# The experts' results are added into the residual on the chip by one-hot products, in place of a scatter to memory and a reload

**Profiler page.** The page is one execution under the profiler, slowest core; times in us unless marked ns, Lnnn a source line. Parts: engine busy times, 40 slices in busy tenths (PEclk is TensorE's granted clock), DMA queues, the critical chain, the costliest instruction groups (busy, mean ns, idle before and its releaser), DMA issues. The chain is left out here.

```text
span 3398.9 us, 49119 instructions
## 1 busy us (share of the span) xinstructions
PE 3040.0 (89%) x19327; PEld 2222.8 (65%) x19327; DVE 1646.4 (48%) x2636; ACT 1212.3 (36%) x2082; POOL 364.7 (11%) x366
## 2 busy tenths in 40 slices
PE   7999999999688887788788598898999999889999
PEld 6777888878533333333333385688998685879997
DVE  6872566763521000000000466658883366568873
ACT  4673666762200000000000334434443335435442
POOL 0000332210000000000000000121220000302210
PEclk9999999999889999999999799899999998899999
DMA  5322222224689999999999530023333320023332
GB/s 136 87 78 82 75 69 69 74 75 138 270 343 429 429 429 429 429 429 430 429 429 419 174 87 13 5 76 87 101 112 118 74 66 13 5 86 102 113 106 93
DMA packets 361317, 612.66 MB, mean 180 GB/s; under 512 B 73952, under 2 KB 308224, under 8 KB 336384
## 3 DMA queue, kind: packets, MB, share of 16 engines
q1 hardware_dynamic: 351152, 598.72, 48.0%
q0 software_dynamic: 9216, 8.42, 0.7%
q10 hardware_dynamic: 720, 2.36, 0.2%
HBM read 605.23 MB, written 23.07 MB: 185 GB/s over the span
## 5 line engine op out<-in xcount | busy, mean ns | idle before, releaser
L1902 PE MATMUL ex_up<-ex_W,ex_XT 128*64 128x512 f32 x1024 | 262.2, 670 | 86.3 <-DMA ex_W<-in_w_expert_up_dram 86.3
L1945 DVE TENSOR_TENSOR ex_hid<-ex_sg,ex_up 128x512 f32<-128x512 f32 x32 | 22.0, 688 | 584.7 <-PE ex_up L1902 584.7
L1902 PE MATMUL ex_gp<-ex_W,ex_XT 128*64 128x512 f32 x1024 | 234.4, 611 | 47.8 <-DMA ex_W<-in_w_expert_gate_dram 46.2
L1902 PEld LDWEIGHTS ex_up<-ex_W,ex_XT 128*64 128x64 f32 x1024 | 92.9, 153 | 254.9 <-issue 254.9
L1931 PE MATMUL ex_yp<-ex_W,ex_hT 128*64 128x512 f32 x1024 | 226.8, 594 | 30.7 <-ACT ex_hT L1963 17.9
L1902 PEld LDWEIGHTS ex_gp<-ex_W,ex_XT 128*64 128x64 f32 x1024 | 86.3, 140 | 194.6 <-issue 192.8
L327 PE MATMUL ff_bk<-ff_hc_p,f_hi 128*128 128x256 f32 x704 | 198.5, 282 | 10.8 <-DVE f_lo L3683 5.0
L278 DVE TENSOR_TENSOR b_lo<-b_raw,b_hi 128x1024 fp32r<-128x1024 f32 (+1 forms) x121 | 147.8, 1228 | 109.5 <-ACT b_hi L269 109.2
L328 PE MATMUL ff_bk<-ff_hc_p,f_hi 128*128 128x256 f32 x704 | 197.4, 280 | 0.0
L329 PE MATMUL ff_bk<-ff_hc_p,f_lo 128*128 128x256 f32 x704 | 197.2, 280 | 0.0
L1931 PEld LDWEIGHTS ex_yp<-ex_W,ex_hT 128*64 128x64 f32 x1024 | 84.7, 137 | 150.7 <-issue 150.7
(11 more groups left out here) (665 smaller groups left out, 7958.0 us busy)
## 6 DMA issues: line engine op xcount, KB each, us to landing
ex_W<-in_w_expert_up_dram SPq DMA_DIRECT2D x64, 2048.0 KB, 37.3
ex_W<-in_w_expert_down_dram SPq DMA_DIRECT2D x64, 2048.0 KB, 38.4
ex_W<-in_w_expert_gate_dram SPq DMA_DIRECT2D x64, 2048.0 KB, 37.4
b_raw<-in_w_in_dram SPq DMA_DIRECT2D x88, 512.0 KB, 3.7
f_raw<-in_w_gate_up_dram SPq DMA_DIRECT2D x66, 512.0 KB, 4.6
f_raw<-in_w_down_dram SPq DMA_DIRECT2D x44, 512.0 KB, 3.8
gw_raw<-in_w_gate_up_dram SPq DMA_DIRECT2D x22, 512.0 KB, 3.7
m_raw<-in_w_in_dram SPq DMA_DIRECT2D x20, 512.0 KB, 3.9
```

The lines of the kernel that those rows point to most:

```text
L1902: ins = pe.matmul(ps[part[e], :], XT[b][:, q, part[e]], row_view(slots[e], KD)[:, q, :], start=(q == 0), stop=(q == KD - 1))
L1945: v.tensor_tensor(hid[:], sg[:], u_ps[:], ALU.mult).then_inc(hid_ready, 1)
```

**Old kernel.**

| | before |
|---|---|
| time, median of 3 | 3393.01 us (3392.23 to 3397.52) |
| span of the profiled execution | 3398.9 us |
| busy: PE, DVE, ACT, POOL | 3040.0, 1646.4, 1212.3, 364.7 us |
| gate, up and down products, records | 1024 each, 32 of each for a pair |
| turning x, turning hid, in one pair | 1.16 and 0.65 us |
| one copy or product of 128x512 on DVE (L2071, L1945) | 691 and 688 ns |
| scatters in the experts' stage (L2016) | one for each pair, about 1.0 us of POOL each |

**Task.**

```python
h   = rms_norm(x) ; proj = h @ w_in             # one block: attention and scan branches,
x   = x + merged @ w_out                        # merged into the residual x (512 x 1024)
h2  = rms_norm(x)
# 64 experts, the top 2 of one group of 8 for each of 512 tokens: 1024 assignments
hid = silu(xblk @ w_gate[e]) * (xblk @ w_up[e])   # w_gate, w_up: 1024 x 512 per expert
yb  = hid @ w_down[e]                             # w_down: 512 x 1024 per expert
out = zeros(512, 1024).at[buf_tok].add(yb * buf_w[:, None])
x   = x + out ; x = rms_norm(x)
# then two layers of a second kind (mixers and a feed-forward), which start with an rms_norm of x
```

**Change tried.** The residual x stays where it is. For each pair, VectorE makes a 128 x 512 matrix S of zeros and ones (slot by token), the result is weighed and split into a high and a low fp32r part (ScalarE and VectorE), and TensorE multiplies S by both parts: eight placements of 128 tokens x 512 columns, two products each. VectorE adds each placement from PSUM to x. The placements of pair p are interleaved with the gate and up products of pair p+1; those of the last pair stand alone. They alternate over two banks, one of them the bank in which hid is turned. The routing stage also makes the list of shares, and the combine stage loses its joins. The tenth place of the ring becomes a place of its own, loaded in the merge stage; a constant table of 128 columns goes, tables of angles are made at pairs 8 to 11 over another constant (which is loaded again), and the dynamic DMA scratch is set to 1024.

```diff
                 W.load_until(sp, base + 4)
+                ring.load(sp, ring.FREE)
                 sp.wait_ge(turned, 2 * KD)
...
+ROPES_FROM = 8
...
-                sp.dma_start(x_rows, k.x[:]).then_inc(x_stored, 16)
                 sp.wait_ge(lg_done, NT)
                 ring.load_over_h(sp)
                 sp.wait_ge(turned, 2 * NT)
                 sp.wait_ge(rows_stored, 16 * NT)
                 ring.load_over_rows(sp)
-                sp.wait_ge(h_ready, NT)
-                sp.wait_ge(x_stored, 16)
-                sp.wait_ge(gathered[0], 16)
-                ring.load_over_x(sp)
...
+                pe.wait_ge(shares_in, 1)
+                for a in range(A):
+                    ins = pe.matmul(acc[2][:, P:P + NPAIR], place_r[:, a, :].bitcast(F32), in_pair[:, a, :], start=(a == 0), stop=(a == A - 1))
+                ins.then_inc(shares_ready, 1)
...
+                v.tensor_tensor(in_pair, in_pair, per(weights[:].rearrange("p c t -> p (c t)"), NPAIR), ALU.mult).then_inc(shares_in, 1)
...
-    SIZE, OWN, OVER_H = 10, 6, 2
-    OVER_ROWS, OVER_X = SIZE - 2, SIZE - 1
+    SIZE, OWN, OVER_H = 10, 7, 2
+    OVER_ROWS, FREE = SIZE - 1, 6
...
-        XT, Y = dbl("XT", [P, KD, P]), dbl("Y", [P, D])
+        XT = dbl("XT", [P, KD, P])
+        Yhi, Ylo = (k.sb(f"ex_Y{part}", [P, D], F32R, ctx) for part in ("hi", "lo"))
...
+        S = k.sb("ex_S", [P, T], F32R, ctx)
...
+        j_ps = [k.banks(ctx, 1, "ex_jp")[0], h_ps]
...
+        def place(pe, p, s, t):
+            if t == 0:
+                pe.wait_ge(y_lo, p * 2 + (s + 1))
+            if s == 0 and t == 0:
+                pe.wait_ge(s_ready, p + 1)
+            u = 4 * s + t
+            if not isinstance(p, int) or p * 8 + u >= 2:
+                pe.wait_ge(j_taken, p * 8 + (u - 1))
+            out = j_ps[t % 2]
+            pe.matmul(out[:], S[:, t * P:(t + 1) * P], Yhi[:, s * 512:(s + 1) * 512], start=True, stop=False)
+            pe.matmul(out[:], S[:, t * P:(t + 1) * P], Ylo[:, s * 512:(s + 1) * 512], start=False, stop=True).then_inc(j_done, 1)
+
+        def product(pe, ps, b, slots, counts, places):
             for e in range(GR):
                 pe.wait_ge(loaded[slots[e]], counts[e])
             for q in range(KD):
                 for e in range(GR):
                     ins = pe.matmul(ps[part[e], :], XT[b][:, q, part[e]], row_view(slots[e], KD)[:, q, :], start=(q == 0), stop=(q == KD - 1))
+                if q % 2 and q < KD - 1 and places is not None:
+                    place(pe, *places, q // 2)
             return ins
 
-        def gate(pe, p, b, at):
+        def gate(pe, p, b, at, places=None):
             pe.wait_ge(xt_taken, p + 1)
             if not isinstance(p, int) or p >= 1:
                 pe.wait_ge(silu_done, p)
-            product(pe, g_ps, b, *at(0)).then_inc(g_ready, 1)
-
-        def up(pe, p, b, at):
+            product(pe, g_ps, b, *at(0), places).then_inc(g_ready, 1)
+            if places is not None:
+                place(pe, *places, NT - 1)
...
+        def up(pe, p, b, at, places=None):
...
+            if not isinstance(p, int) or p >= 1:
+                pe.wait_ge(j_taken, p * 8)
...
-        def take_y(e, copy, s, taken, p, b, rnd):
-            e.wait_ge(y_ready, p + 1)
-            if not isinstance(p, int) or p >= 2:
-                e.wait_ge(scattered[b], rnd * 16)
-            copy(Y[b][:, s * 512:(s + 1) * 512], y_ps[s][:]).then_inc(taken, 1)
+            v.tensor_tensor(hid[:], hid[:], u_ps[:], ALU.mult).then_inc(hid_ready, 1)
+
+        def seat_tokens(v, p, column):
+            v.wait_ge(u_ready, p + 1)
+            for t in range(NT):
+                ins = v.tensor_scalar(S[:, t * P:(t + 1) * P], k.c("iota"), column, float(-t * P), ALU.subtract, ALU.is_equal)
+            ins.then_inc(s_ready, 1)
+
+        def weigh_hi(a, p, column):
+            for s in range(2):
+                a.wait_ge(y_ready, p * 2 + (s + 1))
+                a.activation(Yhi[:, s * 512:(s + 1) * 512], y_ps[s][:], ACT.Copy, scale=column).then_inc(y_hi, 1)
+
+        def weigh_lo(v, p, column):
+            for s in range(2):
+                at = slice(s * 512, (s + 1) * 512)
+                v.wait_ge(y_hi, p * 2 + (s + 1))
+                v.scalar_tensor_tensor(Ylo[:, at], y_ps[s][:], column, Yhi[:, at].bitcast(F32), ALU.mult, ALU.subtract).then_inc(y_lo, 1)
+
+        def add(v, p):
+            for s in range(2):
+                for t in range(NT):
+                    x = k.x[:, t, s * 512:(s + 1) * 512]
+                    v.wait_ge(j_done, p * 8 + (4 * s + t + 1))
+                    v.tensor_tensor(x, x, j_ps[t % 2][:], ALU.add).then_inc(j_taken, 1)
 
         def silu(a, p):
             a.wait_ge(g_ready, p + 1)
             if not isinstance(p, int) or p >= 1:
-                a.wait_ge(hid_ready, p)
-            a.activation(sg[:], g_ps[:], ACT.Silu).then_inc(silu_done, 1)
+                a.wait_ge(h_turned, p)
+            a.activation(hid[:], g_ps[:], ACT.Silu).then_inc(silu_done, 1)
...
-                def scatter(p):
-                    b = p % 2
-                    if p >= 2:
-                        g.wait_ge(scattered[b], p // 2 * 16)
-                    g.wait_ge(y_taken_v, p + 1)
-                    g.wait_ge(y_taken_a, p + 1)
-                    g.indirect_dma_start(y_rows, bass.IndirectOffsetOnAxis(sidx[:, p:p + 1], 0), Y[b][:], None, bounds_check=NA - 1, oob_is_err=False).then_inc(scattered[b], 16)
-
-                gather(1)
-                for p in range(PAIRS):
-                    if p + 2 < PAIRS:
-                        gather(p + 2)
-                    scatter(p)
+                for p in range(1, PAIRS):
+                    gather(p)
...
+                    gate(pe, p, p % 2, at, (p - 1, 0) if p >= 1 else None)
+                    up(pe, p, p % 2, at, (p - 1, 1) if p >= 1 else None)
                     if p + 1 < PAIRS:
                         turn_x(pe, p + 1, (p + 1) % 2, (p + 1) // 2)
                     down(pe, p, p % 2, at)
+
+                def place_all(p):
+                    for s in range(2):
+                        for t in range(NT):
+                            place(pe, p, s, t)
+
+                place_all(PAIRS - 1)
...
                 for p in range(PAIRS):
+                    if p >= 1:
+                        add(v, p - 1)
                     make_hid(v, p)
+                    seat_tokens(v, p, token[:, p:p + 1])
                     if p + 1 < PAIRS:
                         take_x(v, p + 1, (p + 1) % 2)
-                    take(p, p % 2, p // 2)
-                    if p % 2 == 0 and p // 2 < len(ropes):
-                        ropes[p // 2].angles(v)
+                    weigh_lo(v, p, share[:, p:p + 1])
+                    n, odd = divmod(p - ROPES_FROM, 2)
+                    if not odd and 0 <= n < len(ropes):
+                        ropes[n].angles(v)
+                add(v, PAIRS - 1)
...
+                    weigh_hi(a, p, share[:, p:p + 1])
...
-                def join(t):
-                    v.wait_ge(y_loaded[t], 32)
-                    for c in range(2):
-                        ins = v.scalar_tensor_tensor(k.x[:, t, :], Y[:, c, t, :], weights[:, c, t:t + 1], k.x[:, t, :], ALU.mult, ALU.add)
-                        if c == 0:
-                            v.drain()
-                    ins.then_inc(summed, 1)
...
+    nc = _bacc.Bacc("TRN2", target_bir_lowering=False, num_devices=1, dynamic_dma_scratch_size=1024)
```

More of the change, by code:

```diff
@@ L41, in shape_constants @@
     parts["ident"] = (r == c)
-    for name, hd in (("turn64", 64), ("turn32", 32)):
+    for name, hd in (("turn32", 32),):
         half = hd // 2
@@ L76, in shape_constants @@
     parts["rw_keep"] = np.broadcast_to((np.arange(T) % 64 != 0)[None, :], (P, T))
-    first = ["ident", "turn64", "neg_wide", "upto", "before", "later", "ones", "freq64", "freq64_signed", "freq32", "rank", "iota", "expert_slot", "ret_state"]
+    first = ["ident", "neg_wide", "upto", "before", "later", "ones", "freq64", "freq64_signed", "freq32", "rank", "iota", "expert_slot", "ret_state"]
     at, where = 0, {}
@@ L98, in __init__ @@
         self.sb("top", [P, nc.sbuf_top % LEVEL // 4], side="right")
+        self.consts_at = self.next_left()
         self.consts = self.sb("consts", [P, FIRST_COLS])
@@ L1463, in stage_route @@
 @stage
-def stage_route(k, norm_w, w_gr, b_gr, w_er, b_er, h2, h2_rows, x_rows, ring, X, gathered, gidx, sidx, xend, weights):
+def stage_route(k, norm_w, w_gr, b_gr, w_er, b_er, h2, h2_rows, ring, X, gathered, gidx, token, share, xend):
     nc = k.nc
@@ L1487, in stage_route @@
         place_r, pair_r = (k.sb("rt_" + n, [P, A, w], F32R, ctx) for n, w in (("is_place", P), ("is_pair", NPAIR)))
-        is_pair = pair_r[:].bitcast(F32)
-        gf, sf = t_("gf", [P, NPAIR]), t_("sf", [P, NPAIR])
+        sf, weights = t_("sf", [P, NPAIR]), t_("weights", [P, 2, NT])
```

(112 more changed lines are left out.)

79 lines of the change are left out of this document (29 added, 50 removed).

**After the run.** Change in run time: +1.1%.

The changed kernel takes 3435.83 us (median of 4, 3429.39 to 3437.98) against 3393.52 (4 runs): a ratio of 1.0114, 95% interval 1.0098 to 1.0129. It is slower, by 39 us going by the ratio and 42 us going by the medians; forecast were 11 us faster. The profiled execution has a span of 3427.6 us and is the fastest of the four.

A forecast was written before the change was run, and what follows sets the result against it. The prediction took the experts' stage as bound by its weight stream (DMA share 1.01 at 429 GB/s). Its terms, -6 + 3 - 6 - 1.5 + 0.5 = -10 us, gave 3382 us, 8 times in 10 between 3371 and 3402.

The forecast's parts named there:

- A tie, so I count two thirds of 9.5 us: Experts' stage: TensorE 29.5 us per pair against stream 29.6, so 6 of the 9.5 us from removed scattered rows counted.
- 5 us per pair for 16 products: TensorE, each pair: 16 fp32r products of 512 columns take 3.6 us, 5 allowed with the switching between shapes.
- The strongest way to the other side: Experts' stage: switching costs 0.4 us or more per placement, stage grows about 50 us, 3440 us; slower by over 0.2%: 0.16.
- TensorE's need before at 24.1 us: Experts' stage, kernel before: TensorE needs about 7.1 x 3 + 1.16 + 0.65 + 1 = 24.1 us per pair.
- The end of the stage: 2.5 us forecast: Behind the last pair's placements: the stage's end takes 2.5 us, part of 9.5 us in place of 15.3.
- scatter, reload and join take 15.3 us: Behind the last down products, kernel before: 15.3 us, to be replaced by 9.5, counted as -6 us.
- 7 forecast: Behind the last down products: eight placements alternating over two banks with DVE, about 0.85 us each, 7 us.
- its lost joins: Combine stage: held by ScalarE as much as by DVE, so dropping its joins saves 1.5 us more.
- The 0.5 us for a longer routing: Routing stage: its longer work costs 0.5 us.
- The 3 us for what lies open in the last pair: Last pair: the interleaved placements and the late hidden product lie open, costing 3 us.
- VectorE has time for the additions: Experts' stage: DVE's added eight times 0.69 us per pair fits its idle time.

**Why the prediction was wrong.**

**The main cause.** The change moves work from the DMA queues, which could not take more, to TensorE, which had room, but not enough. With 16 products more per pair of experts (eight placements of two products each, which bring a pair's result to its tokens' rows of x), interleaved in eight places with products of half the array, TensorE needs 30.10 us per pair where it needed 23.16. Before, a pair took 29.33 us on average, set by the weight stream. Over 31 pairs that is 24 of the 38 us lost up to the next layer; the other two costs are two tables that VectorE makes in the stage (13 us) and the stage's end (3.5 us more than before). That TensorE's own work sets the pair is shown from two sides: with one of the two products of each placement left out the kernel took 3394.6 us in place of 3435.8, and with all products kept but placed two at a time 3398.5 us.

**"A tie, so I count two thirds of 9.5 us": the step that failed.** I set a TensorE of 29.5 us per pair against a stream of 29.6, and counted a gain from the 4 MB of scattered rows that leave the stream. But the kernel before did not run at the stream's pace from the start: ten tiles lie loaded when the stage begins, its second to fourth pair took 23.2 us and those behind about 30, and it averaged 29.33 us. Against that my own 29.5 was already a loss of 5 us, not a gain of 6. Without the scatter the stream does allow less, 29.0 us per pair on average: the run with one product of each placement left out, where TensorE needed 28.2 us, and the run with placements in twos and without tables and loop, where it needed 28.8, both took that. So the gain was there to have, 11 us over 31 pairs, but only for a TensorE that needs less than 29 us, and it needed 30.10. No wait for weights is left in the changed stage, against 145 us before. (The saving itself was also rounded: 4.2 MB at 429 GB/s are 9.8 us.)

**The placement, mis-sized.** I allowed 5 us per pair for 16 products of 0.23 us, which is 0.17 us for each change over and back; the trace shows 0.81 us per placement, 6.4 us for the eight, and 0.5 us more because the hidden product, which VectorE makes and TensorE then turns, comes behind the last addition. The visit to the other shape costs 0.35 us each time: with the same products placed two at a time, and so half as many changes, the pair fell from 30.10 to 28.80 us. The Trainium skill, "TensorEngine Tiling (Array Packing)", section Key Properties, says that changing the tiling mode, not just the tile, drains the engine. By that rule the price hangs on the number of changes and not of products, and the run with placements in twos agrees.

**The strongest way to the other side had the right mechanism, and its time was near by luck.** I had named it as switching between half-array and full-array products at 0.4 us or more for each placement, which would give 3440 us; 0.35 us and 3435.8 were measured. But its pair of 31.5 us was too long, partly since I had put TensorE's need before at 24.1 us where a pair with its weights ready took 23.16, and its stage grew by 50 us where the measured pairs give 24. The tables and the stage's end, which it did not hold, made up the difference.

**The rotary tables were not in the sum.** They keep VectorE for 9 us each. Before, when they were made at the first and the third pair, nothing waited for them. Now the placements need an addition from VectorE every 2.5 us with only two banks between, so TensorE stands 4.3 and 4.6 us and then runs for 3 to 5 us at a granted clock near 0.5; the two pairs are 5.9 and 7.2 us longer than the others, 13 us in all. With the tables left out the last down products ended 12.4 us earlier; the time of the whole kernel fell by 6 us, which its interval does not tell from 12.

**The end of the stage: 2.5 us forecast, 11.3 measured.** I had read 2.5 us from the kernel before, between the last issue of the reload and the next stage. There the walk through the loop for further experts lay beside the scatter and the reload, in the 11 us in which VectorE did nothing either. (I have described that loop as having no rounds; it has four rounds of two skipped bodies each.) With the reload gone it ends last. With the loop left out of the changed kernel the gap was 1.1 us and the next stage began 9.4 us earlier; the medians differ by 10 us, but the interval of that run does not show this by itself. The kernel before, without the loop, did not move (ratio 1.001, and the next stage began at 1892.9 in place of 1893.1 us). In the gap the trace has three fetches of instructions, some 3 us apart, and no other traffic. The Trainium skill, "Runtime: NRT & Kernel Launch", section Instruction fetch mechanics, says that a taken branch out of the fetched window waits for a fetch; the three fetches agree, though no run here tells fetching from the branches themselves or from reading the loop's count.

**What was right.** That scatter, reload and join take 15.3 us from the path behind the last product; they were replaced by 7.4 us of placements (7 forecast) and the 11.3 of the stage's end. That the combine stage gains little from its lost joins (1.5 forecast, 1.7 measured). The 0.5 us for a longer routing do not show: routing and the first pair together are 1.3 us shorter. The 3 us for what lies open in the last pair are no separate term, as every pair had it open. What was right too: that VectorE has time for the additions, tables aside: between the second pair and the last down products they do not stop TensorE at other pairs, but for those 0.5 us before the hidden product; and that the stream has no slower rate of its own: it was at 430 GB/s again as soon as TensorE kept up.

With placements in twos, without tables and without the loop the kernel took 3376.9 us (ratio 0.995 to the kernel before, 0.9936 to 0.9965), 59 us less than the changed kernel. What the change saves is there, but smaller than the three costs together. The tables and the loop are work that the program cannot simply drop, so that run is an account and not a better kernel.

**What to carry to other kernels.**

When work goes from a saturated queue to an engine with idle time, compare the engine's new total per round with the round as it was measured on average, head start included, and not with the stream's rate. An idle engine in a stream-bound stage may have no more room than its waits. Count the changes between array shapes on TensorE as a price of their own and group the products of the other shape. And look at what lay hidden beside the part that is removed, here a loop whose bodies are all skipped and tables on VectorE: it costs nothing in the old profile and comes to light in the new one.

**What the runs showed of the hardware.**

- A visit from half-array float32 products to full-array fp32r products of 512 columns and back costs about 0.35 us beyond the products' 0.23 us each, whether two or four products are in it: 2.53 us from one single placement to the next, 4.71 for two in a group. Going from the fp32r products to full-array float32 work costs nothing extra (0.23 us), going to half-array work 0.1 us.
- Ten tiles of 2.1 MB, 49 us of stream, lay loaded before a stage of some 930 us. An engine needing 28.2 us per pair against a stream of 29.6 then waited for it only 6.5 us in all, and held its pace up to the 26th of 32 pairs. By an estimate from these paces about 21 of the 49 us could be used.
- A loop of four rounds with two skipped bodies in each, on five engines, made the gap at the stage's end 11.25 us, where it is 1.13 us without the loop.
- The stages behind the change, with the same instructions, took 1491.8 us in the profile of the changed kernel and 1509.6 in that without the tables, single executions both; effects of some 10 us are better read from the stage than from the total.
